# High and low halves of the weights made for two quarters of a block at a time

## What was changed

From the last hidden block of section 0 on, which makes the high parts of the first output block, ScalarE makes the high parts of quarters 0 and 1 in one instruction, and those of 2 and 3 in another (1024 columns each). VectorE makes the low parts in the same pairs. A pair of high parts waits until both quarters of the block before have been used, and the low part waits for the pair. TensorE's waits and products, the ring, `w_parts` and the layout are as they were. The low pair of quarters 2 and 3 stands where that of quarter 3 stood, behind the gathered row.

```diff
+            def high_pairs(b):
+
+                k = b % SLOTS
+                act.wait_ge(S[f"slot{k}"], 16 * (b // SLOTS + 1))
+                for q in (0, 2):
+                    act.wait_ge(S["w_used"], 4 * b + q - 2)
+                    act.activation(w_parts[:, q:q + 2, 0, :], ring[:, k, 512 * q:512 * q + 1024].rearrange("p (a b) -> p a b", a=2), ACT.Copy).then_inc(S["w_hi"], 2)
+
...
-                    high(0, a + b + 1)
+                    if s == 0 and b + 1 < n:
+                        high(0, a + b + 1)
+                    else:
+                        high_pairs(a + b + 1)
                     gelu(s, b)
...
                     if k + 1 < n or s + 1 < SECTIONS:
-                        high(0, b0 + k + 1)
+                        high_pairs(b0 + k + 1)
...
             def low(b, q):
 
-                dve.wait_ge(S["w_hi"], 4 * b + q + 1)
-                tt(w_parts[:, q, 1, :], ring[:, b % SLOTS, 512 * q:512 * (q + 1)], w_parts[:, q, 0, :].bitcast(F32),
-                   ALU.subtract).then_inc(S["v_lo"], 1)
+                dve.wait_ge(S["w_hi"], 4 * b + q + 2)
+                tt(w_parts[:, q:q + 2, 1, :], ring[:, b % SLOTS, 512 * q:512 * q + 1024].rearrange("p (a b) -> p a b", a=2),
+                   w_parts[:, q:q + 2, 0, :].bitcast(F32), ALU.subtract).then_inc(S["v_lo"], 2)
...
-                    for q in range(3):
-                        low(a_block(s) + b, q)
+                    low(a_block(s) + b, 0)
                     if b == 0:
                         evacuate(s - 1, 6)
                     for g in gather_at(s, "u", b):
                         gathered(g)
-                    low(a_block(s) + b, 3)
+                    low(a_block(s) + b, 2)
...
                     low(j, 0)
                     if k + 1 < SECS[s]:
                         weighted(s, k + 1)
-                    low(j, 1)
                     hidden_low(s, k)
-                    low(j, 2)
                     for g in gather_at(s, "v", k):
                         gathered(g)
-                    low(j, 3)
+                    low(j, 2)
```

## The program it belongs to

```python
def peer_ffn(x, w_peer_q, peer_keys, peer_u, peer_v):
    ...  # picks 16 experts of 128*128 for each token and head: eidx, gate g
    def expert_block(args):
        xb, eb, gb = args
        u = jnp.take(peer_u, eb, axis=0)
        act = jax.nn.gelu(jnp.einsum('td,thkd->thk', xb, u))
        v = jnp.take(peer_v, eb, axis=0)
        return jnp.einsum('thk,thkd->td', gb * act, v)
```

## Where the time went without the edit

| | before |
|---|---|
| median of 3 runs | 2567.75 us |
| the profiled execution's own time | 2567.54 us |
| span of the profile | 2565.7 us |
| TensorE (PE) busy | 2341.6 us (91%) |
| VectorE (DVE) busy | 1603.1 us (62%) |
| ScalarE (ACT) busy | 1077.1 us (42%) |
| GpSimd (POOL) busy | 868.9 us (34%) |

### Profiler output for the unedited kernel

One profiled execution on the slowest core, in us unless ns is written; L12 is line 12 of the kernel. 1 busy time (PEld: TensorE's weight loads), 2 busy tenths in 40 slices (PEclk: granted clock), 3 DMA queues, 4 the chain that ended last, 5 costly groups with the idle time before them and its releaser, 6 DMA issues.

```text
span 2565.7 us, 43286 instructions
## 1 busy us (share of the span) xinstructions
PE 2341.6 (91%) x16878; PEld 2194.2 (86%) x16878; DVE 1603.1 (62%) x2614; ACT 1077.1 (42%) x1994; POOL 868.9 (34%) x621
## 2 busy tenths in 40 slices
PE   5799849759898999898889999999999999999998
PEld 4578647545686999898889999999999999999998
DVE  2921875560212348646757888877767888877866
ACT  3334323211434344454444444444454444444443
POOL 3577750300564568964480111111101111111100
PEclk9899955555898999999999999999999999999999
DMA  4243310200534244456668888888877888888864
GB/s 181 99 151 131 134 58 1 58 2 21 184 132 164 102 145 149 165 181 187 196 219 287 342 327 344 311 313 315 316 283 295 327 344 329 312 312 316 333 207 165
DMA packets 110507, 541.23 MB, mean 211 GB/s; under 512 B 11230, under 2 KB 44430, under 8 KB 48462
## 3 DMA queue, kind: packets, MB, share of 16 engines
q1 hardware_dynamic: 52262, 363.94, 39.6%
q0 software_dynamic: 19632, 137.95, 13.2%
q10 hardware_dynamic: 38496, 37.80, 4.6%
HBM read 508.85 MB, written 27.85 MB: 209 GB/s over the span
## 4 chain that ended last, share of the span: by engine, by line
PE 52%; issue 22%; POOL 20%; DVE 2%; DMA 2%; POOLq 1%; ACT 0%; ACTq 0%; SPq 0%; DVEq 0%
POOL w_parts L420 20%; PE psum L1548 16%; PE psum L1549 16%; PE psum L1550 16%; PE psum L1450 1%; PE psum L1451 1%; PE psum L1437 1%; DVE small L1002 1%; DMA experts<-xs_tmp 1%; PE psum L1404 1%; DVE experts L771 1%; PE psum L1421 0%; DMA arena<-u_tmp 0%; POOLq L419 0%; DMA arena<-in_x 0%
## 5 line engine op out<-in xcount | busy, mean ns | idle before, releaser
L517 ACT ACTIVATE w_parts<-ring 128x512 fp32r<-128x512 f32 x1296 | 817.5, 632 | 1124.0 <-PE psum L1550 846.1
L420 POOL TENSOR_TENSOR w_parts<-ring,w_parts 128x512 fp32r<-128x512 f32 x464 | 654.9, 1421 | 478.4 <-ACT w_parts L517 469.9
L771 DVE TENSOR_TENSOR w_parts<-ring,w_parts 128x512 fp32r<-128x512 f32 x832 | 563.2, 690 | 292.9 <-ACT w_parts L517 292.8
L1548 PE MATMUL psum<-x_parts,w_parts 128*128 128x256 f32 (+1 forms) x2304 | 663.3, 288 | 22.3 <-POOL w_parts L420 14.0
L1549 PE MATMUL psum<-x_parts,w_parts 128*128 128x256 f32 (+1 forms) x2304 | 659.6, 286 | 0.0
L1550 PE MATMUL psum<-x_parts,w_parts 128*128 128x256 f32 (+1 forms) x2304 | 659.6, 286 | 0.0
L1548 PE MATMUL psum<-h_parts,w_parts 128*128 128x256 f32 x2048 | 581.3, 284 | 9.3 <-DVE h_parts L771 9.3
L1549 PE MATMUL psum<-h_parts,w_parts 128*128 128x256 f32 x2048 | 580.9, 284 | 0.0
L1550 PE MATMUL psum<-h_parts,w_parts 128*128 128x256 f32 x2048 | 580.7, 284 | 0.0
L1548 PEld LDWEIGHTS psum<-x_parts,w_parts 128*128 128x128 f32 x2304 | 442.0, 192 | 26.3 <-POOL w_parts L420 16.2
L1549 PEld LDWEIGHTS psum<-x_parts,w_parts 128*128 128x128 f32 x2304 | 442.1, 192 | 0.0
(11 more groups left out here) (197 smaller groups left out, 2510.1 us busy)
## 6 DMA issues: line engine op xcount, KB each, us to landing
ring<-in_peer_u SPq DMA_DIRECT2D x128, 1024.0 KB, 4.8
ring<-in_peer_v SPq DMA_DIRECT2D x128, 1024.0 KB, 4.9
ring<-in_w_in SPq DMA_DIRECT2D x32, 1024.0 KB, 4.8
ring<-in_w_out SPq DMA_DIRECT2D x16, 1024.0 KB, 4.8
ring<-in_w_pq SPq DMA_DIRECT2D x16, 1024.0 KB, 4.7
g_tmp<-experts ACTq DMA_DIRECT2D x16, 1024.0 KB, 7.4
experts<-g_tmp ACTq DMA_DIRECT2D x16, 1024.0 KB, 7.0
arena<-in_x SPq DMA_DIRECT2D x4, 1024.0 KB, 8.0
```

Source lines behind the costliest of these rows:

```text
L420: pool.tensor_tensor(w_parts[:, q, 1, :], ring[:, k, 512 * q:512 * (q + 1)], w_parts[:, q, 0, :].bitcast(F32), ALU.subtract).then_inc(S["w ...
L517: act.activation(w_parts[:, q, 0, :], ring[:, k, 512 * q:512 * (q + 1)], ACT.Copy).then_inc(S["w_hi"], 1)
L771: return dve.tensor_tensor(out, a, b, op)
L1548: pe.matmul(out, w_parts[:, q, 0, c], moving(0), start=start, stop=False)
```

## A guess before measuring

The prediction took TensorE, busy throughout where the change acts, to bound the kernel. It added stalls of 66, 4 and 25 us to 2567.75 us, giving 2663 us, and predicted 2660 us, range 2620 to 2690.

## Timing with the edit

New time over old: 1.0385, so slower.

The changed kernel takes 2665.77 us (median of 4 runs, 2665.32 to 2667.05) against 2567.61 us before (4 runs): ratio 1.0385, 95% interval [1.0367, 1.0403], 98.2 us slower. The profiled execution took 2666.12 us, its span is 2664.3 us.

A forecast was written before the change was run, and what follows sets the result against it.

The forecast's parts named there:

- TensorE sets the pace, so the saved fixed costs buy nothing: Where the change acts, TensorE is busy for all 200 us, so savings on ScalarE and VectorE gain nothing by themselves.
- The wide instructions take 1.09 and 1.23 us: Estimated times at 1024 columns: 1.09 us for ScalarE's high part, 1.23 us for VectorE's low part.
- Alone, the high and the low part of a pair, 2.41 us with hand-overs, just fit in the 2.57 us that are left: A pair's two wide steps need 2.41 us of the 2.57 us left before TensorE needs the pair.
- The order alone: In output blocks, gate product and h's low part now follow the whole pair; no separate cost was given for order.
- 0.52 us for each output block, 66 us: High part through h's low part takes 3.09 us instead of 2.57: a 0.52 us stall in each of 127 blocks.
- the room of 2.57 us: Two quarters, 2.88 us, less 0.31 us from TensorE's next weight load to ScalarE's start on the freed slot.
- 4 us more in output blocks with a gathered row: With a row between pairs, the second pair is ready at 3.45 against 2.88 us: 0.57 replaces 0.52, over 72 blocks.
- 0.45 us in each of the 56 hidden blocks with a row, 25 us: In hidden blocks with a row, 5.90 against 5.45 us: 0.45 us lost in each of 56, 25 us.
- nothing is regained: Stalls are never made up afterwards, because TensorE has no slack.
- The sum: 2567.75 us before, plus 66 and 4 for output blocks and 25 for hidden blocks, gives 2663 us.

## Afterwards

### Why the prediction was right

The main cause: making two quarters at a time takes a quarter off the lead. A pair's turn starts only when both of its quarters are free, two quarters (2.88 us) before TensorE needs it instead of three (4.32 us), and in the output blocks four steps must then follow each other before TensorE may start the next block: high part 1.06, low part 1.23, gate product 0.34, h's low part 0.34 us net. With hand-overs they fill 3.11 us, TensorE needs 3.26 us more until ScalarE can start the next first pair, and nearly every output block takes 6.37 to 6.44 us instead of 5.76: 80.7 of the 98.2 us. The rest, 17.6 us, falls on the hidden blocks, where the low part of the second pair, now one long step behind a gathered row's 2.29 us, comes too late. With the gate product and h's low part moved ahead of the first low pair, both wide instructions kept, the kernel took 2603.39 us instead of 2665.77; with the gathered rows' instructions cut to 64 columns as well, it took 2570.63 us.

- **TensorE sets the pace, so the saved fixed costs buy nothing.** Right. VectorE's busy time fell by 45 us and ScalarE's by 86 us, and the kernel became 98.2 us slower.
- **The wide instructions take 1.09 and 1.23 us.** Right within 3%: 1.060 and 1.224 us. On fixed costs, the Trainium skill, in "VectorE: DVE Perf Modes", section "The TRN2 errata", gives (N+151)/0.96 ns for an fp32 tensor_tensor add of N columns, and advises tiles of at least 512 so that the fixed part weighs less. The trace agrees with the formula for the subtraction here (690 ns at 512, 1224 at 1024); the advice is about the engine's own time, which was not the limit here.
- **Alone, the high and the low part of a pair, 2.41 us with hand-overs, just fit in the 2.57 us that are left.** They fit, though the room was 2.48 us (see below): with the gate product and h's low part moved ahead of the pair and the gathered rows' instructions cut to 64 columns, the kernel took 2570.63 us and TensorE was busy for all of a 200 us window.
- **The order alone.** The forecast put the cost on what follows the wide pair, not on the order as such; with narrow instructions in the new order the kernel took 2566.03 us, ratio 0.9989 [0.998, 0.9999].
- **0.52 us for each output block, 66 us.** The mechanism is right, the size too small: 0.61 us in a plain block. The steps took 3.11 us against 3.09; the term that was off is the room of 2.57 us. It was two quarters, 2.88 us, less 0.31 us from TensorE's first weight load of the next quarter to ScalarE's start, read at a quarter of the kernel before where ScalarE started about 0.04 us after the end of the matmul that freed the slot, as it did for three quarters of each block. In the changed kernel it starts 0.12 us after that matmul for the first pair and 0.10 for the second; the distance from the weight load is 0.40 us (1961.55 to 1961.95), and the room is 2.48 us. In 104 of the 128 output blocks the hand-over from h's low part to TensorE also takes 0.12 instead of 0.05 us, which makes 6.44 of 6.37. The output blocks lost 80.7 us together, against the 70 predicted for them (66 + 4). The Trainium skill, in "TensorE: Matmul & The Clock Gate", section "Step-by-step: what each phase is for", says that TensorE pulls weight loads ahead of matmuls in flight. The trace agrees: in a running stream a load starts 0.11 us before its matmul, with the matmul before still running, and after a wait the load and the first matmul start together (1958.68 and 1958.69). The loads still follow each other at 0.11 to 0.12 us, so this is not where the missing 0.09 us went.
- **4 us more in output blocks with a gathered row.** This step failed. The forecast let a wait of 0.57 us for the second pair take the place of the 0.52 us and set the block's length. In the trace TensorE's weight loads idle 0.39 us for the second pair in the middle of such a block and then 0.19 us at its end; a plain block has one wait of 0.63 us at its end, and both take 6.44 us. The next first pair's chain has started before the wait in the middle and goes on through it, and it alone sets the length. With the row's instruction cut from 2.35 to 0.28 us the output blocks stayed as long (87.6 against 86.3 us over TensorE's own need of 5.76 us a block). Only once that chain is shortened does the row show: with the gate product and h's low part moved ahead 22.9 us remain over, and 6.5 with the rows cut short too.
- **0.45 us in each of the 56 hidden blocks with a row, 25 us, and nothing is regained.** The mechanism and the size of one wait are right, their number is not, and "nothing is regained" failed: 17.6 us were lost, and TensorE's weight loads show 40 waits of 0.3 to 0.6 us in the hidden blocks, 36 of them of 0.40 to 0.49. While TensorE waits for the second pair, the first pair's quarters have long been used, so the two other engines go ahead and start the next row earlier relative to TensorE, and the next wait is gone. In the trace two neighbouring blocks, each with a row, are followed by the next at 5.77 and 6.16 us, 0.41 us over 5.76 for the two together. The rows cut to 64 columns, alone, brought the stretches of hidden blocks from 492.0 to 477.2 us.
- **The sum.** 95 us were forecast and 98.2 measured; 11 us too little on the output blocks and 7 too much on the hidden ones nearly cancel. That the time was hit so closely is in part luck: it was hit more closely than its terms.

The two halves of the change don't add up to the whole. High parts in pairs alone cost 82 us (2650.38 against 2568.42), since h then still stands behind the same serial steps; low parts in pairs alone cost 34 us (2602.18); both together 98.

### What to carry to other kernels

When a buffer of n parts is refilled in steps of two, the lead shrinks by a part while each step of the refill takes nearly twice as long (here 632 to 1060 and 690 to 1224 ns): write down the serial chain from "freed" to "ready" with everything that stands behind it in the queue, and compare it with what the consumer still has to do. Where it only just fails, moving work that doesn't need the pair into the time in which its engine waits for the pair can win back most (here 62 of 98 us), whereas saving instructions on engines that wait anyway wins nothing. Count stalls with the whole loop and not one at a time: two late parts in one iteration overlap, and a stall often gives the next iteration a head start.

### What the runs showed of the hardware

In the changed kernel the time from the end of h's low part to TensorE's first weight load comes at two levels, 0.05 and 0.12 us. The short one is that of the first four and the last four output blocks of each section, the long one that of all between. The kernel writes the former out one by one and runs the latter as a loop, and there the trace has one more instruction of TensorE's sequencer, a register operation of 0.03 us that starts 0.04 us after h's low part, ahead of the weight load.

GpSimd's instruction that issues a gather starts once VectorE has finished a row, and its length goes with what VectorE does right behind that row. In nearly all cases it took 0.94 us where VectorE idles after a shortened row, 1.14 us where two or three narrow instructions follow without a gap (before, and with the new order alone) and 1.68 us where one wide low part follows (as changed). With only ScalarE's instructions in pairs, two narrow low parts follow each row, and it took 1.14 us for the rows of peer_u but 1.75 us for more than half of those of peer_v, so the number of instructions does not decide it. It costs nothing here, as the next row is there in time; why it grows was not tested.
